# Gated FFN with a width-3 convolution: two passes of 1024 tokens instead of five windows in three groups

## The chip, the cores and the metric

One Trainium2 chip, all eight NeuronCores, the same program on each. The metric is the device time in microseconds of the slowest core for one execution. The batch of 24 sequences is split by sequence, three to a core; the cores don't talk to one another.

## The reference

Each sequence has 2048 tokens of width 1024. A layer is a mixer (retention heads and an S5 state space model side by side) and a gated MLP with a centred depthwise convolution of width 3 along the tokens. The change lies in the MLP:

```python
def _conv_ffn(h, w_up, conv_w, conv_b, w_down):
    z = h @ w_up                                  # (L, 1024) @ (1024, 5632)
    zp = jnp.pad(z, ((0, 0), (1, 1), (0, 0)))
    z = zp[:, :-2] * conv_w[0] + zp[:, 1:-1] * conv_w[1] + zp[:, 2:] * conv_w[2] + conv_b
    val, gate = jnp.split(z, 2, axis=-1)
    return (jax.nn.gelu(gate) * val) @ w_down     # (L, 2816) @ (2816, 1024)

x = x + mixer(rms_norm(x))                        # not changed
x = x + _conv_ffn(rms_norm(x), ...)
y = rms_norm(x)
```

## The kernel before

Per sequence a core runs norm, input projections, heads, S5 output, output projection and FFN; every engine has its own program, written out in order, and semaphores tie them. A name such as `v_c2[s, w, c, 1]` is a count that an earlier instruction leaves; `wait_ge` stops its engine there, and what is queued behind on the same engine stands too.

The FFN works with channels on the partitions. The 5632 channels are 44 tiles of 128: value tile c and gate tile 22 + c belong together (`vg` 0 and 1, c from 0 to 21). The tokens are cut into five windows of at most 410 (`WINDOWS`), in three groups (`GROUPS`: windows 0 and 1, 2 and 3, 4). A unit k is one pair of tiles c in one window: 44, 44 and 22 units in the groups. For a unit

- TensorE (`pe_ffn`, 1558) runs 8 matmuls per half into one PSUM bank each, up to 412 columns wide: the window and a token on each side, so that the convolution needs nothing of the neighbour. Units alternate between banks 0, 1 and 2, 3; a half waits for `v_c2` of unit k-2.
- ScalarE (`act_ffn`, 855) evicts each half with the centre tap's factor and the bias into `acc[k % 2][vg]`, in float32. The first half waits for `g_aT` of unit k-2, that is until GpSimd has used the accumulator. After both evictions comes the Gelu (836) of unit k-1, from `acc` into `glb`.
- VectorE (`dve_ffn`, 1239 and 1244) adds the left and the right tap with a scalar_tensor_tensor each, one input from PSUM and one from `acc`: both halves' left taps, then both halves' right taps.
- GpSimd (`pool_ffn`, 640 and 642) multiplies Gelu and value into `aT`, in bf16, a ring of 1024 tokens for all 22 channel tiles.

After the second unit of the next group `down` (1543) runs the down-projection of the group before: 6, 6 and 4 tiles of 128 tokens, 44 matmuls of 512 columns each, into banks 4 to 7. For each tile VectorE (`finish`, 1222) adds the residual, which SyncE has loaded to `x1` (489), ScalarE squares (843), GpSimd makes the root (`rstd`, 567 and 569), VectorE scales into `yo` (1227) and SyncE stores it (494).

SyncE issues the loads in a hand-written order. `w_up` comes in pairs of channel tiles, 1 MB each, into `NWU` = 3 buffers (476), once per group and so 33 times per sequence. At the start of the FFN its queue holds w_up pairs 1 and 2, then all of w_down (504), three tiles of x1, the final norm's weights (507), then the further w_up pairs. `sp_norm_ahead` loads the next sequence's first four x tiles and the norm's weights `nmixb` after the last unit's matmuls, ahead of the last stores.

Of the kernel before, what the change touches and what calls it, by code (L numbers as in the profile page):

```python
# [100 lines left out]
def emit(nc, counts):  # L101
# [38 lines left out]
    with contextlib.ExitStack() as st:  # L140
        big = st.enter_context(nc.sbuf_tensor("big", [128, CAP // 2], BF16))
        ph = [st.enter_context(nc.psum_tensor("ph%d" % i, [128, 1024], F32)) for i in range(4)]
# [100 lines left out]
        xt = [at(132.5 + 4 * i, 4096, F32) for i in range(NX)]  # L243
        hbs = [at(152.5 + 2 * i, 2048) for i in range(2)]
        nmixb = at(156.5, 4096, F32)
        junk = at(160.5, 2048)
        wv = at(162.5, 8192, BF16, "p (k n) -> p k n", k=8)
        wu = at(170.5, 8192, BF16, "p (k n) -> p k n", k=8)
        WSm = [at(130 + 16 * i, 16384, BF16, "p (g r k m) -> p g r k m", g=16, r=2, k=2) for i in range(2)]
# [96 lines left out]


# [1315 lines left out]
```

## Time and profile before

| | |
|---|---|
| times shown | 3217.09 and 3311.47 us, median 3264.28 |
| the profiled execution | 3151.6 us, its slowest core's span 3149.9 |
| spans of the eight cores | 3131.2 to 3149.9 us, mean granted TensorE clock 0.938 to 0.943 |
| TensorE, VectorE | busy 2640.7 (84%), 1944.4 us (62%) |
| ScalarE, GpSimd | busy 1277.2 (41%), 925.8 us (29%) |
| loads of w_up | 99 of 1024 KB, 4.9 us from issue to landing |
| load of w_down | 3 of 5632 KB, 27.8 us |
| load of x1, store of y | 48 each of 512 KB, 4.4 and 2.9 us |

A busy share is a mean over stages with different limits. In the timeline a row merges neighbouring instructions of one line; in brackets stands how long the engine was idle before it, and who released it. The granted clock is 1.00 at 2.4 GHz and 0.50 at 1.2 GHz. A matmul's row ends later than the next one starts, as they are pipelined: what a matmul costs is read from the distance of starts.

### The profile page before, as it was taken

To read this page: it belongs to the slowest core of one execution; us is meant where nothing else is said; L and a number is where in the kernel's file an instruction comes from. 1 tells how busy PE (TensorE), PEld (TensorE's weight loads), DVE (VectorE), ACT (ScalarE), POOL (GpSimd) and SP (SyncE) were. 2 spreads that over 40 slices of the span, in tenths; PEclk is the share of its full clock that TensorE was granted. 3 is DMA by queue.
4 is the path that set the end of the run, shared out by engine and by line. 5 is a ranking of instruction groups with operands and counts; after the bars stand their busy time and mean duration, and the time that the engine had idled before them with its cause. 6 is when DMAs were issued, how large, how long until landed. Compare 5 with 4: busy or idle time off the path is not lost.

```text
span 3149.9 us, 46072 instructions; the slowest of 8 cores (3131.2 to 3149.9 us)
## 1 busy us (share of the span) xinstructions
PE 2640.7 (84%) x14664; PEld 1354.9 (43%) x14664; DVE 1944.4 (62%) x2896; ACT 1277.2 (41%) x2099; POOL 925.8 (29%) x1041
## 2 busy tenths in 40 slices
PE   0279887579999998978598999998988679999998
PEld 0245443334444444534254444444534344444444
DVE  7945977246737464688356737554587536746744
ACT  1244235435525344232455525433414445524523
POOL 3001565212313222164322313222055322313312
PEclk9789998789999999999699999999999889999999
DMA  9346465976232245100657222243300368222242
GB/s 108 80 111 188 61 77 94 116 240 219 81 105 84 82 154 180 67 24 18 109 177 242 94 101 87 81 161 138 111 24 24 74 142 273 107 93 95 81 142 79
DMA packets 125257, 356.48 MB, mean 113 GB/s; under 512 B 12928, under 2 KB 59648, under 8 KB 109184
## 3 DMA queue, kind: packets, MB, share of 16 engines
q1 hardware_dynamic: 85488, 317.38, 32.1%
q0 software_dynamic: 39536, 36.16, 9.0%
q8 instruction: 125, 2.05, 0.3%
q14 instruction: 108, 0.88, 0.1%
HBM read 321.55 MB, written 86.49 MB: 130 GB/s over the span
## 4 chain that ended last, share of the span: by engine, by line
PE 52%; DVE 17%; issue 10%; ACT 8%; DMA 5%; POOL 4%; SPq 2%; another core or an unknown queue 1%; DVEq 0%; ACTq 0%; POOLq 0%
PE ph L1543 14%; PE ph L1558 13%; PE ph L1393 6%; PE ph L1518 5%; ACT big L855 4%; PE ph L1345 3%; PE ph L1314 2%; DVE big L1000 2%; POOL big L640 2%; DVE big L1244 2%; DMA big<-s5taps_s 2%; DVE big L1239 2%; DVE big L1174 1%; DVE big L1171 1%; DVE big L1177 1%
## 5 line engine op out<-in xcount | busy, mean ns | idle before, releaser
L1558 PE MATMUL ph<-big 128*128 128x412 bf16 (+2 forms) x5280 | 982.7, 341 | 50.1 <-DVE big L1244 32.9
L1558 PEld LDWEIGHTS ph<-big 128*128 128x128 bf16 x5280 | 500.0, 98 | 531.8 <-issue 175.5
L855 ACT ACTIVATE big<-ph,big 128x410 f32<-128x410 f32 (+1 forms) x660 | 423.1, 689 | 446.9 <-POOL big L640 321.9
L1239 DVE SCALAR_TENSOR_TENSOR big<-ph,big 128x410 f32<-128x410 f32 (+2 forms) x660 | 405.9, 644 | 262.8 <-ACT big L855 261.9
L640 POOL TENSOR_TENSOR big<-big 128x410 bf16<-128x410 f32 (+2 forms) x330 | 319.2, 967 | 668.2 <-ACT big L836 668.2
L1393 PE MATMUL ph<-big 128*128 128x512 bf16 x1920 | 464.9, 391 | 4.1 <-DVE big L1120 4.1
L1543 PE MATMUL ph<-big 128*128 128x512 bf16 x2112 | 457.3, 379 | 0.0
L1244 DVE SCALAR_TENSOR_TENSOR big<-ph,big 128x410 f32<-128x410 f32 (+1 forms) x660 | 391.2, 634 | 0.0
L1543 PEld LDWEIGHTS ph<-big 128*128 128x128 bf16 x2112 | 206.7, 98 | 248.4
L1393 PEld LDWEIGHTS ph<-big 128*128 128x128 bf16 x1920 | 189.0, 100 | 216.4 <-issue 36.3
L604 POOL TENSOR_TENSOR big<-big 128x512 bf16<-128x512 f32 x96 | 146.5, 1526 | 441.0 <-DVE big L1120 438.1
L567 POOL TENSOR_SCALAR big<-big 128x1 f32<-128x1 f32 x144 | 38.2, 266 | 698.5 <-ACT big L843 423.4
L843 ACT ACTIVATE big<-big 128x1024 bf16<-128x1024 f32 x48 | 50.7, 1057 | 391.7 <-DVE big L1222 391.7
L1518 PE MATMUL ph<-big 128*128 128x512 bf16 x768 | 177.6, 387 | 24.9 <-DMA big<-wO_s 22.5
L1222 DVE TENSOR_TENSOR big<-ph,big 128x512 f32<-128x512 f32 x96 | 61.8, 685 | 210.6 <-PE ph L1543 210.6
L836 ACT ACTIVATE big<-big 128x410 f32<-128x410 f32 (+1 forms) x330 | 178.3, 540 | 17.2 <-DVE big L1244 17.2
L1120 DVE TENSOR_TENSOR big<-ph,big 128x512 f32<-128x512 f32 x192 | 131.1, 683 | 38.5 <-PE ph L1393 35.7
L1227 DVE SCALAR_TENSOR_TENSOR big<-big 128x1024 f32<-128x1024 f32 x48 | 64.2, 1337 | 122.6 <-POOL big L569 122.6
L1200 DVE TENSOR_TENSOR big<-ph,big 128x512 f32<-128x512 f32 x96 | 65.1, 690 | 104.9 <-PE ph L1518 61.6
L1314 PE MATMUL ph<-big 128*128 128x512 bf16 x384 | 99.4, 407 | 27.7 <-ACT big L712 25.2
L1518 PEld LDWEIGHTS ph<-big 128*128 128x128 bf16 x768 | 74.5, 99 | 110.8 <-issue 32.9
L1273 PE MATMUL ph<-big 128*128 128x128 bf16 x128 | 14.0, 308 | 121.6 <-DVE big L1000 121.6
(179 smaller groups left out, 3086.6 us busy)
## 6 DMA issues: line engine op xcount, KB each, us to landing
big<-wU_s SPq DMA_DIRECT2D x99, 1024.0 KB, 4.9
big<-x SPq DMA_DIRECT2D x96, 512.0 KB, 5.5
x_s<-big SPq DMA_DIRECT2D x48, 512.0 KB, 3.7
big<-x_s SPq DMA_DIRECT2D x48, 512.0 KB, 4.4
y<-big SPq DMA_DIRECT2D x48, 512.0 KB, 2.9
big<-wD_s SPq DMA_DIRECT2D x3, 5632.0 KB, 27.8
big<-wI_s SPq DMA_DIRECT2D x24, 512.0 KB, 3.8
big<-s5sum_s SPq DMA_DIRECT2D x6, 2048.0 KB, 13.2
```

Source lines behind the costliest of these rows:

```text
L604: gpsimd.tensor_tensor(out=dst[:, tsl], in0=r1[rr], in1=r2[rr], op=ALU.add).then_inc(*g_rot(s, h, which, ui))
L640: inst = gpsimd.tensor_tensor(out=aT[:, c, a % RING:a % RING + cut - a], in0=glb[k % 2][:, 0:cut - a], in1=acc[k % 2][0][:, 0:cut - a], op ...
L836: scalar.activation(out=glb[k % 2][:, 0:b - a], in_=acc[k % 2][1][:, 0:b - a], func=AF.Gelu_apprx_tanh).then_inc(*a_gl(s, w, c))
L855: scalar.activation(out=acc[k % 2][vg][:, 0:b - a], in_=pbf((k % 2) * 2 + vg)[:, off:off + b - a], func=AF.Identity, scale=cw[:, ch, 1:2], ...
L1120: vector.tensor_tensor(out=dst[ui % 2], in0=pbf((h * 20 + n) % 4), in1=table[:, tb * 512:(tb + 1) * 512], op=ALU.mult).then_inc(*v_r(s, h, n))
L1239: vector.scalar_tensor_tensor(out=A_[:, lo:n], in0=pbf((k % 2) * 2 + vg)[:, off + lo - 1:off + n - 1], scalar=cw[:, vg * NCT + c, 0:1], in ...
L1244: vector.scalar_tensor_tensor(out=A_[:, 0:hi_], in0=pbf((k % 2) * 2 + vg)[:, off + 1:off + 1 + hi_], scalar=cw[:, vg * NCT + c, 2:3], in1= ...
L1314: inst = tensor.matmul(pbf(2 + t % 2), lhsT=hT[:, kt, t * 128:(t + 1) * 128], rhs=wv[:, kt, :], start=kt == 0, stop=kt == 7)
L1393: inst = tensor.matmul(pbf((h * 20 + n) % 4), lhsT=w, rhs=hT[:, kt, tb * 512:(tb + 1) * 512], start=kt == 0, stop=kt == 7)
L1518: inst = tensor.matmul(pbf(b * 2 + hf), lhsT=mixT[:, kt, i * 128:(i + 1) * 128], rhs=wo[:, kt, hf * 512:(hf + 1) * 512], start=kt == 0, st ...
L1543: inst = tensor.matmul(pbf(4 + (i % 2) * 2 + hf), lhsT=aT[:, c, p:p + 128], rhs=wdn[:, c, hf * 512:(hf + 1) * 512], start=c == 0, stop=c = ...
L1558: inst = tensor.matmul(pbf((k % 2) * 2 + vg)[:, 0:z1 - z0], lhsT=wup[n % NWU][:, kt, vg, (c % 2) * 128:(c % 2 + 1) * 128], rhs=h2T[:, kt, ...
```

## The change

The FFN runs in two passes p of 1024 tokens (`HALF`), 22 units u each. A unit now fills all of two banks per half, `ph[u % 2 * 2 + vg]`, with 16 matmuls of 512 columns that follow each other in pairs on the same weights; two units fill all eight banks. There is no extra token at the edges. Token 1023 needs z of token 1024, and token 1024 needs z of 1023: so in pass 0 the last column of z (`zlast`), and the not yet finished sum of token 1023 (`cpart`), are kept for every channel; between the passes VectorE multiplies zlast by the left tap (`zcarry`), and in pass 1 the accumulator is one column longer, begins with cpart, and gets zcarry added to its second column.

- ScalarE: the order is eviction of value, Gelu of the unit before (in place, `glb` is gone), eviction of gate.
- VectorE: left and right tap of value, then of gate, the second operation waiting for the first. In pass 0 a one-element copy of z behind each half, in pass 1 a copy of cpart and a one-element add in each half.
- GpSimd: one product of 1023 and a copy in pass 0. In pass 1 three products: token 1023, tokens 1024 to 1151 into the new `aTx`, the other 896 into `aT[:, c, 0:896]`.
- The down-projection stands behind unit 22 (7 tiles) and at the end (9 tiles). It borrows ph 2 and ph 3; tile 7 takes ph 0.
- y is scaled in place in x1 and stored from there; a buffer's next load waits for the store to land. `yo` is gone.
- Two w_up buffers, 22 loads per sequence. `nmixb` is loaded after the last product. The buffers of the norm stage lie elsewhere.

The core of the diff (places in SBUF, the changed names of waits in other stages and the setting up of `zcarry`'s semaphores are left out):

```diff
-WIN = 410
-GROUPS = [(0, 1), (2, 3), (4,)]
-TILES = [range(0, 6), range(6, 12), range(12, 16)]
-NWU = 3
+HALF = 1024
+TILES = [range(0, 7), range(7, 16)]
+LASTU = 2 * NCT - 1
+NWU = 2
...
 def sp_norm_ahead(sync, s):
     for i in range(NX):
         sync.dma_start(out=xt[i], in_=x_d[s, i * 128:(i + 1) * 128, :]).then_inc(*l_xt[i](s, i))
-        if i == 0:
-            sync.dma_start(out=nmixb, in_=nmix_d.partition_broadcast(128)).then_inc(*l_nm(s))
     if s > 0:
-        sync.wait_ge(*g_aT[s - 1, GROUPS[-1][-1], NCT - 1])
+        sync.wait_ge(*g_aT[s - 1, LASTU])
+    sync.dma_start(out=nmixb, in_=nmix_d.partition_broadcast(128)).then_inc(*l_nm(s))
...
 def load_x1(i):
     if i >= 3:
-        sync.wait_ge(*v_yo[s, i - 3])
+        sync.wait_ge(*st_y[i % 3][s, i - 3])
...
+load_wup(sync, s, 1)
+sync.dma_start(out=wdn, in_=wD.rearrange("(c p) n -> p c n", p=128)).then_inc(*l_wdn(s))
+for i in range(3):
+    load_x1(i)
+sync.dma_start(out=nfbc, in_=nfin_d.partition_broadcast(128)).then_inc(*l_nfb(s))
+for n in range(NWU, NPAIR + NWU):
+    load_wup(sync, s, n)
+store_y(0)
+for n in range(NPAIR + NWU, 2 * NPAIR):
+    load_wup(sync, s, n)
...
 # GpSimd
+for u in range(2 * NCT):
+    p, c = divmod(u, NCT)
+    A_ = acc[u % 2]
+    gpsimd.wait_ge(*a_gl[s, u])
+    if p == 0:
+        gpsimd.tensor_tensor(out=aT[:, c, 0:HALF - 1], in0=A_[:, 1, 0:HALF - 1], in1=A_[:, 0, 0:HALF - 1], op=ALU.mult).then_inc(*g_cp(s, u))
+        gpsimd.tensor_copy(out=cpart[:, c, :], in_=A_[:, :, HALF - 1]).then_inc(*g_aT(s, u))
+    else:
+        gpsimd.tensor_tensor(out=aT[:, c, HALF - 1:HALF], in0=A_[:, 1, 0:1], in1=A_[:, 0, 0:1], op=ALU.mult)
+        gpsimd.tensor_tensor(out=aTx[:, c, :], in0=A_[:, 1, 1:129], in1=A_[:, 0, 1:129], op=ALU.mult)
+        if c == 0:
+            for i in TILES[0]:
+                rstd(gpsimd, a_ss3[s, i], g_rs3(s, i), 4, i)
+            gpsimd.wait_ge(*p_dn[s, TILES[0][-1]])
+        gpsimd.tensor_tensor(out=aT[:, c, 0:HALF - 128], in0=A_[:, 1, 129:HALF + 1], in1=A_[:, 0, 129:HALF + 1], op=ALU.mult).then_inc(*g_aT(s, u))
...
 # ScalarE
+for u in range(2 * NCT):
+    p, c = divmod(u, NCT)
+    for vg in range(2):
+        ch = vg * NCT + c
+        scalar.wait_ge(*p_z[s, u, vg])
+        if vg == 0 and u >= 2:
+            scalar.wait_ge(*g_aT[s, u - 2])
+        scalar.activation(out=acc[u % 2][:, vg, p:p + HALF], in_=ph[u % 2 * 2 + vg], func=AF.Identity,
+                          scale=cw[:, ch, 1:2], bias=cb[:, ch:ch + 1]).then_inc(*a_z(s, u, vg))
+        if vg == 0 and u > 0 and u != NCT + 1:
+            gelu(u - 1)
+    if u == NCT:
+        gelu(u)
+        squares(0)
+gelu(LASTU)
...
 # VectorE
+    for vg in range(2):
+        ch = vg * NCT + c
+        z = ph[u % 2 * 2 + vg]
+        vector.wait_ge(*a_z[s, u, vg])
+        if p == 1 and vg == 0:
+            vector.tensor_copy(out=A_[:, :, 0], in_=cpart[:, c, :]).then_inc(*v_set(s, u))
+        n = HALF - 1
+        vector.scalar_tensor_tensor(out=A_[:, vg, p + 1:p + 1 + n], in0=z[:, 0:n], scalar=cw[:, ch, 0:1],
+                                    in1=A_[:, vg, p + 1:p + 1 + n], op0=ALU.mult, op1=ALU.add).then_inc(*v_c1(s, u, vg))
+        if p == 1:
+            vector.tensor_tensor(out=A_[:, vg, 1:2], in0=A_[:, vg, 1:2], in1=zcarry[:, c, vg:vg + 1], op=ALU.add).then_inc(*v_add(s, u, vg))
+            vector.wait_ge(*v_add[s, u, vg])
+        vector.wait_ge(*v_c1[s, u, vg])
+        if p == 0:
+            vector.scalar_tensor_tensor(out=A_[:, vg, 0:n], in0=z[:, 1:HALF], scalar=cw[:, ch, 2:3],
+                                        in1=A_[:, vg, 0:n], op0=ALU.mult, op1=ALU.add).then_inc(*v_c2(s, u, vg))
+            vector.tensor_copy(out=zlast[:, c, vg:vg + 1], in_=z[:, HALF - 1:HALF]).then_inc(*v_zl(s, u, vg))
+        else:
+            vector.scalar_tensor_tensor(out=A_[:, vg, 0:HALF], in0=z, scalar=cw[:, ch, 2:3],
+                                        in1=A_[:, vg, 0:HALF], op0=ALU.mult, op1=ALU.add).then_inc(*v_c2(s, u, vg))
+    if u == NCT - 1:
+        vector.wait_ge(*v_zl[s, u, 1])
+        vector.tensor_tensor(out=zcarry, in0=zlast, in1=cw[:, :, 0].rearrange("p (v c) -> p c v", v=2), op=ALU.mult).then_inc(*v_zc(s))
+        vector.wait_ge(*g_aT[s, u])
+        vector.wait_ge(*v_zc[s])
+    if u == NCT:
+        finish(0)
...
 # TensorE
+    for vg in range(2):
+        if u == NCT + 1:
+            tensor.wait_ge(*v_x2[s, 5 + vg])
+        elif u >= 2:
+            tensor.wait_ge(*v_c2[s, u - 2, vg])
+            if u - 2 < NCT:
+                tensor.wait_ge(*v_zl[s, u - 2, vg])
+        for kt in range(8):
+            for hf in range(2):
+                inst = tensor.matmul(ph[u % 2 * 2 + vg][:, hf * 512:(hf + 1) * 512], lhsT=wup[n % NWU][:, kt, vg, (c % 2) * 128:(c % 2 + 1) * 128],
+                                     rhs=h2T[:, kt, p * HALF + hf * 512:p * HALF + (hf + 1) * 512], start=kt == 0, stop=kt == 7)
+        inst.then_inc(*p_z(s, u, vg))
+    if u == NCT:
+        down(0)
+down(1)
```

## Rows read from the trace of the kernel before

**Rows 1.** The first line of the page.

```profile
span 3149.9 us, 46072 instructions; the slowest of 8 cores (3131.2 to 3149.9 us)
```

**Rows 2.** The page's groups of instructions: count, busy us, mean ns, idle before.

```profile
L1558 PE MATMUL ph<-big 128*128 128x412 bf16 (+2 forms) x5280 | 982.7, 341 | 50.1 <-DVE big L1244 32.9
```

**Rows 3.** Timeline of TensorE, first FFN: start us, length us, line, shapes, count, [idle before].

```profile
720.97 13.12 PE L1558 MATMUL ph<-big 128*128 128x411 bf16 x64 [1.37 <-ACT big L821]
...
759.57 101.78 PE L1558 MATMUL ph<-big 128*128 128x411 bf16 x544 [0.40 <-DMA big<-wU_s]
861.19 57.14 PE L1543 MATMUL ph<-big 128*128 128x512 bf16 x264
918.16 5.76 PE L1558 MATMUL ph<-big 128*128 128x412 bf16 x32
927.14 20.01 PE L1558 MATMUL ph<-big 128*128 128x412 bf16 x96 [3.21 <-DVE big L1244]
...
959.91 5.96 PE L1558 MATMUL ph<-big 128*128 128x412 bf16 x32 [0.18 <-DVE big L1244]
966.06 5.97 PE L1558 MATMUL ph<-big 128*128 128x412 bf16 x32 [0.18 <-DVE big L1244]
...
1122.85 54.62 PE L1558 MATMUL ph<-big 128*128 128x409 bf16 x288 [2.18 <-DVE big L1244]
...
1215.30 1.06 PE L1304 MATMUL ph<-big 128*128 128x128 bf16 x16
```

**Rows 4.** Windows: busy per engine, then PEclk, DMA share, GB/s.

```profile
717.80:724.60 6.80, 4.64 (x19) 2.43 (x20) 0.54 (x1) 1.65 (x2) 0.00 (x0) 0.50 0.40 130
721.00:740.00 19.00, 17.87 (x91) 9.26 (x92) 10.11 (x18) 9.57 (x15) 3.16 (x3) 0.90 0.94 291
861.00:918.00 57.00, 57.00 (x266) 25.88 (x265) 16.57 (x22) 7.43 (x13) 3.94 (x10) 1.00 0.27 92
```

**Rows 5.** Timeline of all engines over one window unit, from 822.60 us.

```profile
822.60 1.28 ACT L855 ACTIVATE big<-ph,big 128x410 f32<-128x410 f32 x2 [1.29 <-POOL big L640]
...
823.77 0.54 ACT L836 ACTIVATE big<-big 128x410 f32<-128x410 f32 x1
824.45 1.06 POOL L640 TENSOR_TENSOR big<-big 128x410 bf16<-128x410 f32 x1 [1.95 <-ACT big L836]
...
825.60 0.69 ACT L855 ACTIVATE big<-ph,big 128x410 f32<-128x410 f32 x1 [1.29 <-POOL big L640]
```

**Rows 6.** Groups by shape, whole kernel, of GpSimd, VectorE and ScalarE.

```profile
L640 POOL TENSOR_TENSOR big<-big 128x410 bf16<-128x410 f32 x198 | 209.1, 1056 | 419.8 <-ACT big L836 419.8
...
L640 POOL TENSOR_TENSOR big<-big 128x204 bf16<-128x204 f32 x66 | 40.8, 618 | 123.0 <-ACT big L836 123.0
...
L1208 DVE SCALAR_TENSOR_TENSOR big<-big 128x1024 bf16<-128x1024 f32 x48 | 61.3, 1276 | 4.3 <-POOL big L569 4.1
...
L1171 DVE TENSOR_TENSOR big<-big 128x64 f32<-128x64 f32 x45 | 24.6, 547 | 0.0
...
L802 ACT ACTIVATE big<-ph 128x1024 bf16<-128x1024 f32 x24 | 23.1, 1021 | 2.8 <-PE ph L1492 2.7
```

**Rows 7.** Timeline around 922 us, and line 1239 by itself (ns min/median/max).

```profile
922.14 0.63 POOL L640 TENSOR_TENSOR big<-big 128x204 bf16<-128x204 f32 x1
922.36 1.49 DVE L1227 SCALAR_TENSOR_TENSOR big<-big 128x1024 f32<-128x1024 f32 x1 [2.56 <-POOL big L569]
922.71 1.61 POOL L642 TENSOR_TENSOR big<-big 128x206 bf16<-128x206 f32 x1
...
L1239 DVE SCALAR_TENSOR_TENSOR big<-ph,big x660: 624/645/648, 724.8 to 3105.3; 128x409 f32<-128x409 f32 x66, 128x410 f32<-128x410 f32 x66, 128x408 f32<-128x408 f32 x33
```

**Rows 8.** SyncE's DMA issues from 721 us; landing of line 476's loads.

```profile
721.16 18.87 SPq L489 DMA_DIRECT2D big<-x_s  x3
...
741.69 0.66 SPq L476 DMA_DIRECT2D big<-wU_s  x1
...
DMA to landing us min/median/max: 4.7/4.9/17.7
```

More of the change, by code:

```diff
@@ L141, in emit @@
         big = st.enter_context(nc.sbuf_tensor("big", [128, CAP // 2], BF16))
-        ph = [st.enter_context(nc.psum_tensor("ph%d" % i, [128, 1024], F32)) for i in range(4)]
+        pall = st.enter_context(nc.psum_tensor("ph", [128, 4096], F32))
+        ph = [pall[:, i * 1024:(i + 1) * 1024] for i in range(4)]
         M = Mem(big, CAP)
@@ L242, in emit @@
         AHEAD = 2
[L243 to L249, printed above, removed]
+        xt = [at(144.5 + 4 * i, 4096, F32) for i in range(NX)]
+        hbs = [at(160.5 + 2 * i, 2048) for i in range(2)]
+        nmixb = at(164.5, 4096, F32)
+        junk = at(168.5, 2048)
+        wv = at(170.5, 8192, BF16, "p (k n) -> p k n", k=8)
+        wu = at(132, 8192, BF16, "p (k n) -> p k n", k=8)
+        WSm = [at(kb, 16384, BF16, "p (g r k m) -> p g r k m", g=16, r=2, k=2) for kb in (0, 146)]
         M.top = MBASE + 120 * 1024
@@ L1212, in dve_ffn, with finish @@
                 vector.wait_ge(*l_small["cw"][0])
-            def finish(gi):
-                if gi == 0:
+            def finish(p):
+                if p == 0:
                     vector.wait_ge(*l_nfb[s])
-                for i in TILES[gi]:
+                for i in TILES[p]:
                     vector.wait_ge(*p_dn[s, i])
@@ L1250, in dve_ffn @@
                     dve_hb(vector, s + 1, i)
-            finish(len(GROUPS) - 1)
+            finish(1)
         def pe_program(tensor):
@@ L1530, in pe_ffn, with down @@
             tensor.wait_ge(*a_h2T[s, 15])
-            def down(gi):
-                for i in TILES[gi]:
+            def down(p):
+                for i in TILES[p]:
+                    first = i == TILES[p][0]
                     if i == 0:
                         tensor.wait_ge(*l_wdn[s])
-                    if i >= 2:
+                    if first:
+                        tensor.wait_ge(*v_c2[s, NCT - 1 if p == 0 else LASTU - 1, 1])
+                        if p == 0:
+                            tensor.wait_ge(*v_zl[s, NCT - 1, 1])
+                    elif i == TILES[p][1]:
+                        tensor.wait_ge(*v_c2[s, NCT - 1 if p == 0 else LASTU, 1])
+                    else:
@@ L1563, in pe_ffn @@
-            down(len(GROUPS) - 1)
+            for u in range(2 * NCT):
+                p, c = divmod(u, NCT)
+                n = u // 2
+                if u % 2 == 0:
+                    tensor.wait_ge(*l_wup[n % NWU][s, n])
+                for vg in range(2):
[12 more added lines that the diff above has]
+                    down(0)
```

188 lines of the change are left out of this document (55 added, 133 removed).

## The prediction

> **What bounds the kernel now.** I read the page first: the profiled execution spans 3149.9 us [rows 1], its own time is 3151.6 us. Then the groups of instructions: line 1558, the up-projection of the FFN, is the largest [rows 2]. The change touches the FFN and some buffer places of the norm stage, so I went to the timeline of TensorE for one FFN: it begins at 720.97 and the next sequence's transposes begin at 1215.30, so the stage is 494.3 us [rows 3]. Three sequences have such a stage; the other two show the same pattern and length. It holds 110 window units (44, 44 and 22) of 16 matmuls, and 704 matmuls of line 1543. The latter run without a break: 264 in 57.14 us, one per 216 ns, so 152 us for the 704, at granted clock 1.00 (2.4 GHz) [rows 3, 4]. That leaves 342 us for 110 units, 3.1 us each.
>
> Is TensorE the limit in a unit? The reader is to compare two stretches. Right after a down-projection 32 matmuls of 412 columns take 5.76 us; less the 0.34 us of the last one that is 175 ns each, 2.80 us per unit. In the steady loop 32 of the same take 5.96 us, and the next 32 begin 6.15 us after them (959.91, 966.06) [rows 3]. So something else sets the pace. The timeline of all engines names it [rows 5]: ScalarE evicts the two halves from 822.60, its Gelu starts at 823.77, GpSimd multiplies at 824.45, and ScalarE's next pair of evictions, which waited 1.29 us for GpSimd, starts at 825.60. That closes a ring of 3.00 us: two evictions, Gelu and product of one unit run in series, because the eviction of unit k+2 wants the accumulator of k and the Gelu of a unit stands behind both evictions of the next. VectorE and TensorE run beside it with slack.
>
> **The change, part by part.** *Matmuls.* 1760 of up to 412 columns become 44 units x 32 = 1408 of 512 columns per sequence. Nearest row for their price: line 1543, same shape, same weights twice in a row, 216 ns (57.14 less 0.38 for the last, over 263, is 215.8) [rows 3]. A unit costs TensorE 32 x 0.2158 = 6.91 us, 44 of them 303.9 us.
>
> *ScalarE.* Per unit two evictions of 1024 and one Gelu. The 410-element eviction has 0.69 us, a 1024-element PSUM read 1.02 us [rows 5, 6]. I take 1.2 us; 0.69 x 1024/410 = 1.72 us is the upper bound. Gelu grows from 0.54 to about 1.05. Sum 3.5 us (at most 4.8): fits in 6.91.
>
> *GpSimd.* 204 elements take 0.618 us, 410 take 1.056 [rows 6]: 2.13 ns each and 0.18 fixed. Pass 0: 2.36 + a two-element copy 0.2. Pass 1: 1, 128 and 896 elements: 0.19 + 0.46 + 2.09 = 2.74 us.
>
> *The ring.* Now only one eviction stands between two Gelus: 1.2 + 1.05 + 2.74 + 0.35 for three handovers = 5.3 us, less than 6.91. This is the step that frees TensorE.
>
> *VectorE.* Four scalar_tensor_tensor of 1023 or 1024: 0.645 at 410 and 1.276 at 1024 [rows 6, 7], so 1.28 each, 5.1 us (scaled by size alone 1.61 each, 6.4 us). Added: two one-element copies per unit in pass 0; in pass 1 one copy and two adds of one element. Between nothing and the 0.55 us of a 64-element operation [rows 6]; I take 0.15. A half's second operation now stands right behind its first and waits for its end, which drops the overlap: 4 x 0.07. Sum 5.8 us, with the upper small price 6.8. Even so TensorE stays the limit. It reuses banks two units later, so a bank has 10.4 us from its first half's end while 3.9 us are needed. The cover is thin only by the sum: above 6.91 us per unit each microsecond costs 132 us.
>
> *Adds against GpSimd.* Where VectorE reads two SBUF inputs beside GpSimd they take turns: the product of 922.14 holds the scaling of 922.36 (1.49 us instead of 1.28), and the product of 922.71, 0.62 us elsewhere, ends only 0.47 us after it [rows 6, 7]. With one input from PSUM there is no such thing: line 1239 stays within 0.624 to 0.648 us over 660 beside GpSimd's products. The new one-element adds of pass 1 read two SBUF inputs. By my sums the first add of a unit comes 1.4 us after its eviction's end, GpSimd's 1- and 128-element products lie from 1.3 to 1.9 us, and a waiting VectorE goes before the next product (922.36 did). So it waits under 0.5 us: no price, as 0.6 to 1.1 us of slack is there. The Trainium skill (SBUF — State Buffer, "SBUF: two separate sides") has this as an exclusive lock for the whole instruction, the loser fully blocks; the trace agrees, and by the rule an add that misses the gap pays up to the whole 2.09 us product (a rival below).
>
> *Weights.* Two buffers for w_up instead of three, 22 loads per sequence instead of 33. Load 2 waits for unit 1's matmuls and stands behind the 5.6 MB of w_down. Before, SyncE's queue stood from 721.16 to 740, the first reused buffer was issued at 741.69 and landed 17.7 us later (759.4), and TensorE waited 0.4 us at 759.57 [rows 3, 8]. Now 1 MB less lies ahead, 3.6 us at 291 GB/s [rows 4], so about 755.8. TensorE wants it for unit 4: 720.97 + 4 x 6.91 + 1.8 = 750.4. The 1.8 us is half of the 3.6 us that the stage begins at clock 0.50 (1.2 GHz), after the idle pieces before it [rows 4]. So a new stall of about 5 us (0 to 9), and I add 1.7 for 3.4 us at the lower clock after it. Later loads have 13.8 us for 4.9 us.
>
> *Boundaries.* Two instead of three. Before, TensorE stood 3.21 us at 923.9 while the last tile's scaling and GpSimd delayed the next eviction [rows 3, 7], and 2.2 at the second (1122.85) [rows 3]. Now unit 22 is followed by seven down tiles (66.5 us) under which its convolution and the seam column hide; VectorE's wait for the product of unit 21 lies there too, with only unit 22 and the first tile's finish behind it. Unit 23 needs ph 2 and ph 3 free, after v_x2 of tiles 5 and 6 (1.4 us after the last tile), and the second half is wanted 3.5 us after it. Unit 22's big product waits for that tile too; unit 24's eviction, 10 us later, needs it. Price nothing. In pass 1 the first tile reaches channel 21 9.1 us after unit 43, whose product should be done after 8.5: nothing, at most 1.
>
> *Stores and the next norm.* y is scaled in place, so the next x1 load waits for the store to land: about 12 us of chain in 28.5 us that three tiles last. nmixb is now loaded after the last product; the queue behind it (wv, stores) and VectorE's two early normalisations wait some 5 us longer, and tile 9 needs tile 7 added: ready about 17.5, wanted at 19.0 us. Nothing, at most 1. The wu load stays behind the last store, as before.
>
> **Sum.** Per sequence 303.9 + 152.1 (down) + 1.7 (low clock at the start) + 5 + 1.7 = 464.4, against 494.3: 30 us less, 90 in three. 3151.6 - 90 = 3062 us, a factor of 0.9715. The times shown are 3217.09 and 3311.47, median 3264.28, 2.1 to 5.1% above the profiled one. By the factor the median gives 3171 and the lower run 3125. I predict 3125, as the middle of 3062 and 3171 is near it too.
>
> **Rivals.**
> *The add misses the gap (0.12).* Once per unit of pass 1 it sits behind the 896-element product. The ring is then VectorE's: product end, convolution of the first half 1.35, second half 2.65, Gelu 1.15, GpSimd 2.85: 8.0 us. (8.0 - 6.9) x 66 = 73 us: 3135 by the profiled time, 3200 by the lower run, within 2%. For it: the gap is 0.5 us by sums of estimates. Against: a slower VectorE also delays the Gelu, so the two keep step. (It is the lock of the Trainium skill, SBUF — State Buffer, "SBUF: two separate sides".)
> *The clock gives it back (0.08).* TensorE works 456 us without a break. If the granted clock fell to 0.95 there, 3 x 456 x 0.05 = 68 us come back: 3130, and 3196. Against: 1.00 in all 57 us of a down-projection at full load [rows 4].
> *Slower (0.06).* Both adds of a unit, or the seam copy and an add, meet a full product: VectorE needs 5.9 + 2 x 2.1 = 10.1 us, (10.1 - 6.9) x 66 = 211: 3273, or 3340. It decides from 8.3 us per unit (no gain) and 9.2 us (2% slower). Against: GpSimd is busy 2.7 of 6.9 us, and half of it would have to meet both.
> *Forecast (0.74)*, with its own range 3040 to 3171.
>
> **The numbers.** 2% is about what a measurement of this kernel can tell. The forecast is faster by 2.9%, and even without its stall no other sign; a little of the first two rivals may end past 2%: faster 0.76, same 0.18, slower 0.06. The range goes from 3040 (no stall, on the profiled scale) to 3200 (the first rival on the lower run's).
>
> **What would show it.** Up-projection matmuls at 216 ns, units 6.91 us apart, ScalarE no longer released by GpSimd but by TensorE: the ring is gone. A wait of TensorE for wU_s some 28 us into each FFN: the weights. One-element adds of VectorE with 0.1 or with up to 2 us, and units of 8 us in pass 1: the lock. FFN stages of 464 us. I am wrong if TensorE waits for VectorE in every unit, or if the clock is below 1.00 in the stage's middle.

## The result and the profile after

The changed kernel takes 3089.18 us in the median (3051.12 to 3357.59) where the kernel before takes 3195.55 beside it. Both medians also hold executions in which one die had a lower clock, and without these the ratio is 0.9694, 95% interval 0.9634 to 0.9753. The profiled execution is 3058.2 us, its span 3056.6.

The page of the changed kernel, its first line, TensorE's total and the largest groups of the FFN (name, shapes, count | busy us, mean ns | idle before, releaser). They answer to [rows 1, 2, 6]:

```profile
span 3056.6 us, 40409 instructions; the slowest of 8 cores (3032.3 to 3056.6 us)
...
PE 2582.6 (84%) x13608; PEld 1270.2 (42%) x13608; DVE 1883.7 (62%) x2437; ACT 1154.7 (38%) x1505; POOL 900.9 (29%) x975
...
L1573 PE MATMUL ph<-big 128*128 128x512 bf16 x4224 | 925.4, 382 | 15.7 <-DMA big<-wU_s 11.6
...
L847 ACT ACTIVATE big<-ph,big 128x1024 f32<-128x1024 f32 x264 | 318.3, 1206 | 492.7 <-PE ph L1573 492.7
...
L1230 DVE SCALAR_TENSOR_TENSOR big<-ph,big 128x1023 f32<-128x1023 f32 x264 | 338.3, 1281 | 158.2 <-ACT big L847 158.2
...
L634 POOL TENSOR_TENSOR big<-big 128x1023 bf16<-128x1023 f32 x66 | 155.7, 2358 | 353.2 <-ACT big L831 353.2
...
L643 POOL TENSOR_TENSOR big<-big 128x896 bf16<-128x896 f32 x66 | 137.8, 2087 | 0.0
```

The sizes of the operations came as the smaller ones had promised: eviction 1.206 us, scalar_tensor_tensor 1.281, product 2.358 and 2.087. ScalarE's evictions, which GpSimd released before [rows 5], are now released by TensorE (`PE ph L1573`). It waits for work, and no longer for a ring to come round.

The timeline of TensorE over the first FFN, which answers to [rows 3]:

```profile
719.24 30.74 PE L1573 MATMUL ph<-big 128*128 128x512 bf16 x128 [1.37 <-ACT big L821]
755.56 133.26 PE L1573 MATMUL ph<-big 128*128 128x512 bf16 x608 [5.58 <-DMA big<-wU_s]
888.66 66.64 PE L1556 MATMUL ph<-big 128*128 128x512 bf16 x308
955.13 145.20 PE L1573 MATMUL ph<-big 128*128 128x512 bf16 x672
1100.17 85.63 PE L1556 MATMUL ph<-big 128*128 128x512 bf16 x396
1185.64 1.06 PE L1306 MATMUL ph<-big 128*128 128x128 bf16 x16
```

The stage lasts from 719.24 to 1185.64, 466.4 us instead of 494.3. The other two stages last 465.1 and 460.3. The sum of the three is 1391.8 us against 1483.0, so 91.2 of the 93.3 us between the two spans lie in the FFN. Up-projection matmuls: 672 in 145.20 us, 216 ns each; around both down-projections TensorE does not stop. One stop is left, 5.58 us at 755.56 for a load of w_up. The same rows of the second and the third FFN:

```profile
1655.10 30.44 PE L1573 MATMUL ph<-big 128*128 128x512 bf16 x128 [1.37 <-ACT big L821]
1689.44 133.94 PE L1573 MATMUL ph<-big 128*128 128x512 bf16 x608 [3.90 <-DMA big<-wU_s]
2587.86 29.98 PE L1573 MATMUL ph<-big 128*128 128x512 bf16 x128 [1.37 <-ACT big L821]
2619.94 131.39 PE L1573 MATMUL ph<-big 128*128 128x512 bf16 x608 [2.10 <-DMA big<-wU_s]
```

The timeline of all engines over most of a unit in pass 1, answering to [rows 5]:

```profile
1000.34 1.21 ACT L847 ACTIVATE big<-ph,big 128x1024 f32<-128x1024 f32 x1 [2.30 <-PE ph L1573]
1001.45 1.04 ACT L831 ACTIVATE big<-big 128x1025 f32<-128x1025 f32 x1
...
1002.64 0.19 POOL L637 TENSOR_TENSOR big<-big 128x1 bf16<-128x1 f32 x1 [4.26 <-ACT big L831]
1002.78 0.45 POOL L638 TENSOR_TENSOR big<-big 128x128 bf16<-128x128 f32 x1
1002.92 0.33 DVE L1233 TENSOR_TENSOR big<-big 128x1 f32<-128x1 f32 x1
1003.19 2.08 POOL L643 TENSOR_TENSOR big<-big 128x896 bf16<-128x896 f32 x1
...
1003.74 1.21 ACT L847 ACTIVATE big<-ph,big 128x1024 f32<-128x1024 f32 x1 [1.25 <-PE ph L1573]
```

ScalarE: eviction, Gelu of the unit before (1001.45), then 1.25 us of waiting for TensorE. VectorE's one-element add at 1002.92 took 0.33 us instead of 0.15, because the 128-element product of 1002.78 was running: it ended 0.02 us after that product. It did not have to wait for the 896-element product that follows at 1003.19.

Two windows (busy per engine, then granted clock, DMA share, GB/s), answering to [rows 4]:

```profile
755.60:770.00 14.40, 14.40 (x59) 6.11 (x60) 5.84 (x7) 5.25 (x5) 2.49 (x2) 0.87 0.02 8
955.00:1100.00 145.00, 145.00 (x674) 65.70 (x673) 115.51 (x146) 69.67 (x63) 53.66 (x63) 1.00 0.22 76
```

In 145 us of pass 1 at full load the clock is 1.00. After the stop at 755.56 it is 0.87 in the mean of 14 us. The 608 matmuls behind the stops took 133.26, 133.94 and 131.39 us in the three FFNs, and 131.4 is what they take at 216 ns (0.2158 us each): behind the shortest stop, 2.10 us, nothing was lost.

### The profile page after: what moved, and what is told of

The parts are those of the page before. It is cut to its first block, busy times and chain, and to the rows that moved or that the text cites. A ratio compares the mean times of both kernels' runs of the same rounds, so it can differ in the third digit from the quotient of the medians.

```text
span 3056.6 us, 40409 instructions; the slowest of 8 cores (3032.3 to 3056.6 us)
## 1 busy us (share of the span) xinstructions
PE 2582.6 (84%) x13608; PEld 1270.2 (42%) x13608; DVE 1883.7 (62%) x2437; ACT 1154.7 (38%) x1505; POOL 900.9 (29%) x975
## 4 chain that ended last, share of the span: by engine, by line
PE 67%; DVE 13%; DMA 6%; issue 6%; ACT 4%; SPq 2%; another core or an unknown queue 1%; POOL 1%; DVEq 0%; ACTq 0%; POOLq 0%
PE ph L1573 28%; PE ph L1556 15%; PE ph L1395 6%; PE ph L1520 4%; PE ph L1347 3%; PE ph L1316 2%; DVE big L993 2%; DMA big<-s5taps_s 2%; DMA big<-wU_s 2%; DVE big L1167 2%; DVE big L1164 2%; DMA big<-x 1%; DVE big L1170 1%; PE ph L1503 1%; DVE big L1162 1%
## 5 line engine op out<-in xcount | busy, mean ns | idle before, releaser
L1573 PE MATMUL ph<-big 128*128 128x512 bf16 x4224 | 925.4, 382 | 15.7 <-DMA big<-wU_s 11.6
L1573 PEld LDWEIGHTS ph<-big 128*128 128x128 bf16 x4224 | 415.7, 99 | 524.0 <-issue 33.9
L847 ACT ACTIVATE big<-ph,big 128x1024 f32<-128x1024 f32 x264 | 318.3, 1206 | 492.7 <-PE ph L1573 492.7
L1395 PE MATMUL ph<-big 128*128 128x512 bf16 x1920 | 462.6, 390 | 4.1 <-DVE big L1113 4.1
L1556 PE MATMUL ph<-big 128*128 128x512 bf16 x2112 | 456.8, 379 | 0.0
L1230 DVE SCALAR_TENSOR_TENSOR big<-ph,big 128x1023 f32<-128x1023 f32 x264 | 338.3, 1281 | 158.2 <-ACT big L847 158.2
L1556 PEld LDWEIGHTS ph<-big 128*128 128x128 bf16 x2112 | 206.7, 98 | 249.2
L1395 PEld LDWEIGHTS ph<-big 128*128 128x128 bf16 x1920 | 188.8, 100 | 215.5 <-issue 34.2
L634 POOL TENSOR_TENSOR big<-big 128x1023 bf16<-128x1023 f32 x66 | 155.7, 2358 | 353.2 <-ACT big L831 353.2
L1520 PE MATMUL ph<-big 128*128 128x512 bf16 x768 | 174.0, 381 | 24.5 <-DMA big<-wO_s 22.1
L1241 DVE SCALAR_TENSOR_TENSOR big<-ph,big 128x1024 f32<-128x1024 f32 x132 | 169.5, 1284 | 24.2 <-DVE big L1233 24.2
L1237 DVE SCALAR_TENSOR_TENSOR big<-ph,big 128x1023 f32<-128x1023 f32 x132 | 169.3, 1283 | 14.1 <-DVE big L1230 0.5
L831 ACT ACTIVATE big<-big 128x1023 f32<-128x1023 f32 (+1 forms) x132 | 138.2, 1047 | 29.9 <-DVE big L1241 29.9
L643 POOL TENSOR_TENSOR big<-big 128x896 bf16<-128x896 f32 x66 | 137.8, 2087 | 0.0
L1316 PE MATMUL ph<-big 128*128 128x512 bf16 x384 | 99.9, 408 | 22.8 <-ACT big L712 22.6
```

Source lines behind the costliest of these rows:

```text
L634: gpsimd.tensor_tensor(out=aT[:, c, 0:HALF - 1], in0=A_[:, 1, 0:HALF - 1], in1=A_[:, 0, 0:HALF - 1], op=ALU.mult).then_inc(*g_cp(s, u))
L831: scalar.activation(out=acc[u % 2][:, 1, 0:n], in_=acc[u % 2][:, 1, 0:n], func=AF.Gelu_apprx_tanh).then_inc(*a_gl(s, u))
L847: scalar.activation(out=acc[u % 2][:, vg, p:p + HALF], in_=ph[u % 2 * 2 + vg], func=AF.Identity, scale=cw[:, ch, 1:2], bias=cb[:, ch:ch + ...
L1230: vector.scalar_tensor_tensor(out=A_[:, vg, p + 1:p + 1 + n], in0=z[:, 0:n], scalar=cw[:, ch, 0:1], in1=A_[:, vg, p + 1:p + 1 + n], op0=AL ...
L1237: vector.scalar_tensor_tensor(out=A_[:, vg, 0:n], in0=z[:, 1:HALF], scalar=cw[:, ch, 2:3], in1=A_[:, vg, 0:n], op0=ALU.mult, op1=ALU.add). ...
L1241: vector.scalar_tensor_tensor(out=A_[:, vg, 0:HALF], in0=z, scalar=cw[:, ch, 2:3], in1=A_[:, vg, 0:HALF], op0=ALU.mult, op1=ALU.add).then_ ...
```

## The experiments

All ratios are against the kernel before, run on the same chip beside the experiment.

**e1: the order of the Gelu alone, windows of 410 kept.**

```diff
 # kernel before, act_ffn
     for vg in range(2):
         ...
         scalar.activation(out=acc[k % 2][vg][:, 0:b - a], ...)
-    if k > 0:
-        gelu(gi, k - 1)
+        if vg == 0 and k > 0:
+            gelu(gi, k - 1)
```

> The kernel before with one edit: the Gelu of the unit before stands between the two evictions; windows of 410 stay. Theory (rings): ScalarE's ring with GpSimd shortens to eviction, Gelu, product and handovers, 0.59 + 0.54 + 0.14 + 1.06 + 0.10 = 2.4 us, but a new ring through VectorE opens, as the second eviction now waits for the Gelu that waits for all four operations of VectorE: 0.69 + 0.10 + 0.56 + 0.56 + 0.64 + 0.07 + 0.54 + 0.05 = 3.2 us per unit. That is slower than the 3.00 to 3.07 of before: 330 units x 0.15 = +50 us, ratio about 1.015; the second eviction is released by the Gelu's engine or VectorE, not GpSimd. Rival (the order is what earns the time): TensorE's 2.80 us per unit, 330 x 0.24 = -80 us, ratio 0.975.

Measured: 1.0096 (1.0071 to 1.012), a loss of 1% that is clear of its interval and within 2%. The timeline of e1, one unit:

```profile
822.42 0.69 ACT L855 ACTIVATE big<-ph,big 128x410 f32<-128x410 f32 x1 [0.71 <-POOL big L640]
...
823.71 0.55 ACT L836 ACTIVATE big<-big 128x410 f32<-128x410 f32 x1 [0.60 <-DVE big L1244]
824.16 0.68 ACT L855 ACTIVATE big<-ph,big 128x410 f32<-128x410 f32 x1
824.39 1.06 POOL L640 TENSOR_TENSOR big<-big 128x410 bf16<-128x410 f32 x1 [2.07 <-ACT big L836]
824.94 0.64 DVE L1239 SCALAR_TENSOR_TENSOR big<-ph,big 128x409 f32<-128x409 f32 x1 [0.83 <-ACT big L855]
825.50 1.19 DVE L1244 SCALAR_TENSOR_TENSOR big<-ph,big 128x410 f32<-128x410 f32 x2
825.55 0.69 ACT L855 ACTIVATE big<-ph,big 128x410 f32<-128x410 f32 x1 [0.71 <-POOL big L640]
```

GpSimd still releases the first eviction, but its ring no longer sets the pace: an eviction starts at 822.42 and the same one of the next unit at 825.55, after 3.13 us. The Gelu at 823.71 waits 0.60 us for VectorE (line 1244), the second eviction at 824.16 stands behind it, and three of VectorE's four operations (824.94, and two from 825.50) stand behind that eviction. The next Gelu waits for them. The new ring came as named, 3.13 us long where 3.2 was expected. The price was smaller than the forecast one: 1.0% for about 1.5%.

**e2 and e8: both orders, windows of 410 kept.** VectorE does value's two taps, then gate's.

```diff
 # e1, dve_ffn
     for vg in range(2):
         A_ = acc[k % 2][vg]
         vector.wait_ge(*a_z[s, w, c, vg])
         vector.scalar_tensor_tensor(... cw[:, vg * NCT + c, 0:1] ...).then_inc(*v_c1(s, w, c, vg))
-    for vg in range(2):
-        A_ = acc[k % 2][vg]
         vector.wait_ge(*v_c1[s, w, c, vg])
         vector.scalar_tensor_tensor(... cw[:, vg * NCT + c, 2:3] ...).then_inc(*v_c2(s, w, c, vg))
```

> As e1_gelu_only, and VectorE does left and right tap of value, then of gate, as in the changed kernel; windows of 410 stay. Theory: the ring through VectorE loses one operation, 0.69 + 0.10 + 0.65 + 0.07 + 0.64 + 0.07 + 0.54 + 0.05 = 2.8 us, as much as TensorE needs: units of 2.80 to 2.90, 330 x 0.2 = -66 us (range -40 to -80), ratio 0.975 to 0.987. Rival (only the size of the unit pays): 3.0 us per unit and no change.

The profiled execution of e2 took 3082.8 us (span 3081.2), and e2 has no ratio with an interval. e8 is the same kernel once more:

> e2_gelu_and_order once more, for an interval: its one profile had units of 2.77 us and a span of 3081.2. Theory (rings): ratio to the kernel before 0.978 (0.975 to 0.982). Rival (that profile was an accident): 1.0.

Measured: 0.9785 (0.9771 to 0.9799). ScalarE's timeline of e8:

```profile
820.06 0.70 ACT L855 ACTIVATE big<-ph,big 128x410 f32<-128x410 f32 x1 [0.72 <-POOL big L640]
820.99 0.55 ACT L836 ACTIVATE big<-big 128x410 f32<-128x410 f32 x1 [0.23 <-DVE big L1242]
821.44 0.68 ACT L855 ACTIVATE big<-ph,big 128x410 f32<-128x410 f32 x1
822.84 0.69 ACT L855 ACTIVATE big<-ph,big 128x410 f32<-128x410 f32 x1 [0.72 <-POOL big L640]
```

From 820.06 to 822.84 it is 2.78 us per unit, TensorE's own need, and in the second group of windows 544 matmuls follow each other in 96.41 us without a stop of TensorE (from 945.74), 2.83 us per unit. So the two orders together, without larger units, bring 2.1%. The Gelu's order alone costs 1% (e1); VectorE's order alone was not run at this size.

What is left to the changed kernel's 3% can be read from the first FFN, 476.3 us in e8 and 466.4 in the changed kernel. The 110 units of up to 412 columns are 308 us of matmuls where 44 units of 1024 tokens are 303.9. Two waits of 2.83 and 1.83 us behind down-projections are gone. The waits for w_up are about the same, 6.3 us in e8 and 5.6.

**e3: the changed kernel with the Gelu behind both evictions.**

```diff
 # changed kernel, act_ffn
-        if vg == 0 and u > 0 and u != NCT + 1:
-            gelu(u - 1)
+    if u > 0 and u != NCT + 1:
+        gelu(u - 1)
```

> The changed kernel with the Gelu of the unit before behind both evictions again. Theory (rings): two evictions, Gelu, product and handovers are 1.21 + 1.21 + 1.05 + 2.36 to 2.74 + 0.35 = 6.2 to 6.6 us, still below TensorE's 6.91, so nothing moves: units of 6.91 us, within 0.3% of the changed kernel, ratio to the kernel before 0.97. Rival (the Gelu between the evictions carries the gain): units over 7 us and a ratio nearer 1.

Measured: 0.971 (0.9691 to 0.9729), as the changed kernel. The timeline of e3, one unit of pass 0:

```profile
806.33 1.20 ACT L847 ACTIVATE big<-ph,big 128x1024 f32<-128x1024 f32 x1 [2.72 <-POOL big L635]
...
808.37 1.20 ACT L847 ACTIVATE big<-ph,big 128x1024 f32<-128x1024 f32 x1 [0.83 <-PE ph L1573]
...
809.47 1.04 ACT L831 ACTIVATE big<-big 128x1023 f32<-128x1023 f32 x1
...
810.66 2.36 POOL L634 TENSOR_TENSOR big<-big 128x1023 bf16<-128x1023 f32 x1 [4.42 <-ACT big L831]
...
812.96 0.19 POOL L635 COPY big<-big 128x2 f32<-128x2 f32 x1
813.24 1.20 ACT L847 ACTIVATE big<-ph,big 128x1024 f32<-128x1024 f32 x1 [2.73 <-POOL big L635]
```

The old ring is back: the eviction at 813.24 waits for GpSimd. But the round takes 6.91 us, and it holds 0.83 us in which ScalarE waits for TensorE (808.37). Without that the ring would be 6.08 us, under TensorE's 6.91. In pass 1 the same reading gives 6.23 (0.68 us of waiting for TensorE at 1006.07). GpSimd releases ScalarE in 117 of the 132 units of e3, and TensorE loses nothing by it in the loop; only the first down tile of pass 1 waits for the last product, 4.5 us in three FFNs.

**e9: both old orders in the changed kernel, so the size alone** (with what comes with it: matmuls in pairs on the same weights, no extra token at the edges, one boundary less).

```diff
 # e3, dve_ffn
         if p == 1:
             vector.tensor_tensor(out=A_[:, vg, 1:2], ...).then_inc(*v_add(s, u, vg))
-            vector.wait_ge(*v_add[s, u, vg])
+    for vg in range(2):
+        ch = vg * NCT + c
+        z = ph[u % 2 * 2 + vg]
+        if p == 1:
+            vector.wait_ge(*v_add[s, u, vg])
         vector.wait_ge(*v_c1[s, u, vg])
         ...
```

> The changed kernel with both old orders: the Gelu of the unit before behind both evictions, and VectorE's left taps of both halves ahead of the right taps. Theory (rings): two evictions, Gelu, product and handovers are 6.4 to 6.6 us, the ring through VectorE does not close across units with this order of the Gelu, both below 6.91: units of 6.91 us, ratio 0.97 as the changed kernel, the size alone carries the gain. In pass 1 the first down tile may wait 1 to 2 us more for the last product, 3 to 6 us in all. Rival (at least one of the two orders is needed): units above 7.0 and a ratio of 0.98 or more.

Measured: 0.9704 (0.969 to 0.9718). TensorE's timeline of e9, pass 1:

```profile
956.25 145.20 PE L1577 MATMUL ph<-big 128*128 128x512 bf16 x672
1101.29 9.23 PE L1560 MATMUL ph<-big 128*128 128x512 bf16 x42
1110.91 76.56 PE L1560 MATMUL ph<-big 128*128 128x512 bf16 x354 [0.40 <-POOL big L643]
```

672 matmuls take the same 145.20 us. The only mark of the old orders on TensorE is a wait of 0.40 us in the first down tile, whose last channel needs the last product (1110.91); 1.2 us in three stages, where 3 to 6 were expected. The fourth pair, the Gelu between the evictions with VectorE's old order, was not run at this size.

**e4: the changed kernel once more**, as the reference of the next three.

> The changed kernel itself beside the next ones, as their reference: ratio to the kernel before 0.97.

Measured: 0.9728 (0.971 to 0.9745).

**e5: the long product first,** so that VectorE's add meets it.

```diff
 # changed kernel, pool_ffn, pass 1, c > 0
-gpsimd.tensor_tensor(out=aT[:, c, HALF - 1:HALF], ...)
-gpsimd.tensor_tensor(out=aTx[:, c, :], ...)
-gpsimd.tensor_tensor(out=aT[:, c, 0:HALF - 128], ...).then_inc(*g_aT(s, u))
+gpsimd.tensor_tensor(out=aT[:, c, 0:HALF - 128], ...)
+gpsimd.tensor_tensor(out=aTx[:, c, :], ...)
+gpsimd.tensor_tensor(out=aT[:, c, HALF - 1:HALF], ...).then_inc(*g_aT(s, u))
```

> The changed kernel, where GpSimd makes the 896-element product ahead of the 128- and the 1-element one in pass 1 (unit 22 as it was), so that VectorE's first one-element add of a unit meets the long product. Theory (an add with two SBUF inputs waits for the whole product of GpSimd): the add's 0.15 to 0.33 us becomes 1.5 to 2.1 us once per unit, and the ring is VectorE's: units of 7.9 us in pass 1 instead of 6.91, 63 x 1.0 = +62 us (range 40 to 75), ratio to before 0.985 to 0.995. Rival (the short add slips through, or slack hides the wait): units of 6.91, ratio 0.97.

Measured: 0.9714 (0.97 to 0.9728), no loss against e4: the wait came, the loss of 40 to 75 us didn't. The timeline of e5, and its add by itself (ns min/median/max):

```profile
1001.31 2.08 POOL L645 TENSOR_TENSOR big<-big 128x896 bf16<-128x896 f32 x1 [3.60 <-ACT big L835]
1001.60 1.81 DVE L1237 TENSOR_TENSOR big<-big 128x1 f32<-128x1 f32 x1
...
L1237 DVE TENSOR_TENSOR big<-big x132: 143/151/1822, 890.5 to 2962.9; 128x1 f32<-128x1 f32 x132
```

The one-element add ran from 1001.60 to 1003.41, until the product was through. But in the timeline of VectorE in pass 1 only every second unit has such a wait (1.81 us at every fourth of the 40 adds read, 0.15 in all others). A unit with the wait ends later, the next Gelu and product come later by that, and the next first add comes before the product (1008.75, ahead of 1008.88). The mean wait is 0.8 us per unit, and VectorE has 1.4 us of slack (e10 and e11 below).

**e6: the same, with an add that has one SBUF tensor input.**

```diff
-vector.tensor_tensor(out=A_[:, vg, 1:2], in0=A_[:, vg, 1:2], in1=zcarry[:, c, vg:vg + 1], op=ALU.add)
+vector.tensor_scalar(out=A_[:, vg, 1:2], in0=A_[:, vg, 1:2], scalar1=zcarry[:, c, vg:vg + 1], scalar2=None, op0=ALU.add)
```

> As e5_big_product_first, and the one-element add is a tensor_scalar whose addend is a scalar operand, so it has one SBUF tensor input. Theory (it is the two SBUF tensor inputs that make it wait): the add takes 0.15 us again, units of 6.91, ratio 0.97 as the changed kernel. Rival (any VectorE access to SBUF alone, of that size, waits for GpSimd): as e5_big_product_first.

Measured: 0.9699 (0.9686 to 0.9713). The add by itself:

```profile
L1237 DVE TENSOR_SCALAR big<-big x132: 198/204/207, 895.6 to 2960.0; 128x1 f32<-128x1 f32 x132
```

Its longest is 207 ns over 132, in the same place beside the same product (at 1006.69, with the product from 1006.41). The edit changes the kind of operation together with its inputs. But line 1227, another kind again, also stretched with two SBUF tensors [rows 7], so it is the second SBUF tensor input that waits, and not the kind.

**e7: w_down in seven pieces behind the first loads of w_up.**

```diff
 # changed kernel, sp_ffn
-sync.dma_start(out=wdn, in_=wD.rearrange("(c p) n -> p c n", p=128)).then_inc(*l_wdn(s))
-for i in range(3):
-    load_x1(i)
-sync.dma_start(out=nfbc, in_=nfin_d.partition_broadcast(128)).then_inc(*l_nfb(s))
+wD_v = wD.rearrange("(c p) n -> p c n", p=128)
 for n in range(NWU, NPAIR + NWU):
     load_wup(sync, s, n)
+    if n < NPAIR - 2:
+        j = n - NWU
+        cs = slice(j * 3, min(j * 3 + 3, NCT)) if j < 6 else slice(18, NCT)
+        sync.dma_start(out=wdn[:, cs, :], in_=wD_v[:, cs, :]).then_inc(*(l_wdn(s, "part", j) if j < 6 else l_wdn(s)))
+    if n == NPAIR - 2:
+        for i in range(3):
+            load_x1(i)
+    if n == NPAIR - 1:
+        sync.dma_start(out=nfbc, in_=nfin_d.partition_broadcast(128)).then_inc(*l_nfb(s))
```

> The changed kernel, where w_down is loaded in seven pieces, one behind each of the w_up loads 2 to 8, and x1 and the final norm's weights behind w_up loads 9 and 10. Theory (the wait at unit 4 is the backlog of w_down ahead of w_up load 2): TensorE's wait for wU_s, 11.6 us in three sequences, is gone and with it the stretches at the lower clock after it, 1 to 5 us: -12 to -17 us against the changed kernel, -0.4 to -0.55%. Rival (the load is late for another reason, or the next loads come late instead): a wait for wU_s stays, no change.

Measured: 0.9665 (0.9653 to 0.9678), with e4 beside it at 0.9728 (0.971 to 0.9745): the intervals do not touch, and the difference is 0.6%. Against e5 and e6, which have the changed kernel's pace, it is 0.5 and 0.35%; 0.4 to 0.55% was expected. TensorE's timeline of e7 over the first FFN:

```profile
717.76 160.79 PE L1579 MATMUL ph<-big 128*128 128x512 bf16 x736 [1.37 <-ACT big L827]
878.39 66.64 PE L1562 MATMUL ph<-big 128*128 128x512 bf16 x308
944.86 145.20 PE L1579 MATMUL ph<-big 128*128 128x512 bf16 x672
1089.90 85.63 PE L1562 MATMUL ph<-big 128*128 128x512 bf16 x396
```

No stop from 717.76 to the end, 457.6 us; the other two FFNs take 457.2 each, so the three are 20 us shorter than in the changed kernel. The profiled span is only 8.7 us shorter (3047.9 against 3056.6). The stretches between the FFNs last 475.2 and 474.6 us, where those of the changed kernel last 469.5 and 467.7 and those of e3, e4, e5, e6, e9 and e10 between 466.0 and 472.4. Why they are longer is not shown. The edit moves x1 and the final norm's weights as well as w_down, so which of them held the w_up load back is not told apart. This is the fastest version of the study.

**e10 and e11: more work for VectorE.** To see where VectorE becomes the limit, one and then two operations were added per unit; they add 0.0 times the block, so the values stay.

```diff
 # changed kernel, dve_ffn (e10: only for vg == 0; e11: both)
     vector.wait_ge(*v_c1[s, u, vg])
+    vector.scalar_tensor_tensor(out=A_[:, vg, p + 1:p + 1 + n], in0=z[:, 0:n], scalar=0.0,
+                                in1=A_[:, vg, p + 1:p + 1 + n], op0=ALU.mult, op1=ALU.add).then_inc(*v_ex(s, u, vg))
+    vector.wait_ge(*v_ex[s, u, vg])
```

> The changed kernel with one operation more on VectorE per unit: between the two taps of value a third scalar_tensor_tensor that adds 0.0 times the same column block, 1.28 us and its wait, so 1.38 us. Theory (VectorE has slack up to TensorE's 6.91): its 5.46 us per unit in pass 0 become 6.84, still hidden; 6.0 in pass 1 become 7.4, over by 0.5: 66 x 0.5 = +32 us (0 to 60), ratio 0.98. Rival (VectorE's work is on the path already): +1.38 x 132 = +182 us, ratio 1.03.

Measured: e10 has no ratio with an interval; its profiled execution is 3059.5 us, 1.3 us above the changed kernel's. A window of its pass 1, and the same one-element add in two units that follow each other:

```profile
960.00:1100.00 140.00, 140.00 (x651) 63.46 (x649) 129.15 (x160) 67.38 (x60) 53.05 (x60) 1.00 0.21 76
...
999.90 0.15 DVE L1233 TENSOR_TENSOR big<-big 128x1 f32<-128x1 f32 x1
...
1006.73 0.15 DVE L1233 TENSOR_TENSOR big<-big 128x1 f32<-128x1 f32 x1
```

VectorE is busy 129 of 140 us and TensorE all of them: but for about 1 us the operation was hidden, where 32 us were expected. VectorE needs 6.83 us from one unit to the next, not 7.4: the 6.0 us that the expectation started from was too high by 0.5.

> As e10_more_for_vector, with the added operation in both halves of a unit. There VectorE's own pace in pass 1 was 6.83 us per unit (6.73 from the add of one unit to the next was hidden below TensorE's 6.91), and about 6.6 in pass 0. Theory (only what exceeds 6.91 us counts, and then all of it): +1.33 us gives 8.15 and 7.9 us per unit, over by 1.25 and 1.0, 66 x 2.25 = +148 us against the changed kernel (110 to 180): about 3205, ratio 1.01 to 1.03, the slower case reached by this road. Rival (there is more slack than the sum shows, as with one operation more): under +60 us, ratio below 0.99.

Measured: 1.0163 (1.0145 to 1.0181), 1.6% above the kernel before, clear of the interval and still within 2%; profiled at 3212.4 us. VectorE's timeline in pass 1, and TensorE's waits for it:

```profile
1004.67 1.28 DVE L1230 SCALAR_TENSOR_TENSOR big<-ph,big 128x1023 f32<-128x1023 f32 x1
...
1012.84 1.28 DVE L1230 SCALAR_TENSOR_TENSOR big<-ph,big 128x1023 f32<-128x1023 f32 x1
...
PE ph L1576 <- DVE big L1244: 46.9, 99, 0.8
```

From one unit's first tap to the next 8.17 us, where 8.15 was expected. In pass 0 it is 7.95 us (first taps at 801.31 and 809.26). Of 264 x 1.34 = 354 us of added work 154 us came on the path (3212.4 less 3058.2). The part above 6.91 is 66 x (8.17 - 6.91) + 66 x (7.95 - 6.91) = 152 us.

## Why the prediction was right, and where it was wrong

The time lies in the range, faster by more than 2% was given 0.76, and the forecast ratio 0.9715 is inside the interval of the measured 0.9694. Step by step:

- *Matmuls at 216 ns, 6.91 us per unit.* Right, 145.20 us for 672.
- *ScalarE and GpSimd.* Right to 0.01 us (1.2, 1.05, 2.36, 2.09 against 1.206, 1.047, 2.358, 2.087). For GpSimd two shapes of one operation gave a fixed part and a slope that held to two and a half times the size. ScalarE's 1.2 us was picked between 1.02 and 1.72 without a working, so that it fits so well is luck; little hung on it.
- *"This is the step that frees TensorE"*, said of the Gelu between the evictions. Wrong. e3 and e9 take it back, and VectorE's order too, and nothing is lost. The size frees TensorE: in a ring of fixed parts and handovers, units of 1024 cost 6.1 to 6.2 us for 6.91 of TensorE, units of 410 cost 3.00 for 2.80. I had worked out the new ring (5.3 us) but not the old order at the new size. At 410 the two orders together free TensorE (e8) and the Gelu's alone does not (e1). The sign that I had named, ScalarE no longer released by GpSimd, came, but it says nothing of the time: in e3 it is absent and the time is the same.
- *VectorE.* The sum of 5.8 us was too high. One operation more, 1.34 us, led to 6.83 us per unit in pass 1 (e10), and two more to 8.17 (e11), so it was 5.5: neighbouring operations overlap (1001.73 to 1002.92 is 1.19 us for an operation of 1.28), and I had added their full durations. The slack was 1.4 us, not 0.6 to 1.1. The upper sum of 6.8 was also added wrongly: 5.1 + 0.28 + 3 x 0.55 is 7.0, above TensorE's 6.91, so "even so TensorE stays the limit" did not follow from my own bounds. It holds by the measured 0.15 us of the small operations.
- *Adds against GpSimd.* Right to the place: the longest of the 132 adds took 0.33 us, in the gap ahead of the long product. The rival that was built on it had the mechanism (e5: 1.81 us) but a wrong price. I had drawn a ring of 8.0 us in which every unit waits. In e5 the wait moves the next product behind the next add, so it hits every second unit. My own objection, that the two keep step, was the right reading. The slower case was not reached even with 2.7 us more of VectorE's work per unit (e11, 1.6% above the kernel before).
- *Weights.* A stall of 5 us per stage was expected; 5.58, 3.90 and 2.10 us were measured, 3.9 in the mean. The lower clock after it cost 1.9, 2.6 and nothing (1.7 expected). e7 takes the wait away in all three stages, so the backlog ahead of the w_up load is its cause. The first stage, from whose rows the 5 us came, was the worst of the three.
- *The start of the stage.* 1.7 us were set for the lower clock. The first 128 matmuls took 30.74, 30.44 and 29.98 us where 27.8 are their time at 216 ns, so 2.6 us in the mean.
- *Boundaries, stores, next norm.* No wait of TensorE there, as said.
- *Sum.* 464.4 us per FFN stage predicted, 463.9 in the mean; 3062 us for the profiled execution, 3058.2 measured. That it fits to 0.5 us is in part luck: the stall was set 1.1 us too high and the start 0.9 too low.
- *The clock.* 1.00 in the middle of the stage, against the rival that had it fall.
- *The stated time.* 3125 against a median of 3089. The factor was right; the scale was not, as the two times shown were both far above the profiled one and I placed the point between them. The median of ten executions of the kernel before turned out at 3195.55.

## What to carry to other kernels

When a loop is bound by a ring, write down the ring with its fixed parts for the old and for the new size and for both orders before naming the edit that pays: here a larger unit freed the loop by itself, and one reordering of two closed a new ring and cost time. An operation added where an engine had slack was free until the engine's own pace passed the leader's, and from there it cost its whole length; measure that pace from start to start, not as a sum of durations. Try a large transfer that is needed late behind the small ones that are needed soon, in pieces (0.35 to 0.6% here).

## What the runs showed of the hardware

- VectorE and GpSimd take turns where VectorE reads two SBUF tensors, even for a single element: 1.81 us for an operation of 0.15 (e5), ended 0.02 us after the product. With a scalar operand instead of the second tensor it is 0.20 us beside the same product (e6). By the rule of the Trainium skill (SBUF — State Buffer, "SBUF: two separate sides") the pair of ports that the two engines share is held for the whole instruction and the loser blocks; e5 agrees, with 1.81 us beside a product of 2.08.
- The waiting engine goes first: a VectorE operation that waits for one product is served before the next, although nothing but the first stands ahead of that one in GpSimd's queue. The add of 1002.92 ended with the 128-element product, at 1003.25, and not after the 896-element one of 1003.19. The operation of 922.36 went ahead of the product of 922.71, which took 1.61 us instead of 0.62 [rows 7].
- SyncE's own queue stands while its transfers are backed up: three x1 loads took 18.87 us to issue behind w_down [rows 8], and the next w_up load was issued at 741.69, 7.6 us after the matmuls that it waited for had ended (734.1). In the changed kernel the three took 16.48 us and the load was issued at 736.30, when unit 1 had just freed its buffer (736.2 by the matmuls' times). There the lateness lies in the landing, up to 18.9 us after the issue instead of 4.9.
- A stop of TensorE of 5.58 us was followed by a granted clock of 0.87 in the mean of 14 us, and one of 2.10 us cost the matmuls behind it nothing.
